# Out-projection of a transformer layer: split fp32r operands, tiles turned two ahead, weights loaded first through ScalarE's queue

**Profiler page.** How to read it: one execution, slowest core, us unless ns; L and a number is a source line. 1 busy time by engine, 2 the same in 40 slices (tenths; PEclk the granted TensorE clock), 3 DMA queues, 4 the chain that set the end, 5 groups by cost and what they waited for, 6 DMA issues and landing times. The chain is left out here.

```text
span 1692.6 us, 25566 instructions
## 1 busy us (share of the span) xinstructions
PE 1441.1 (85%) x9113; PEld 1187.0 (70%) x9113; DVE 1058.2 (63%) x1513; ACT 735.5 (43%) x1266; POOL 581.3 (34%) x844
## 2 busy tenths in 40 slices
PE   4799998987855999999999997799936999999953
PEld 2588887976645889999999986355535877777741
DVE  2678885251554656666666654576456988888736
ACT  4511112231443555554555431222204888787733
POOL 0331121220045776655766400221002444434310
PEclk8899999998766999999999999899956999999986
DMA  9633221102333323223232211711052999999826
GB/s 361 218 112 112 87 63 40 64 26 71 132 91 84 73 60 75 77 69 81 63 77 65 55 42 48 273 63 63 38 239 80 357 375 367 362 351 348 340 79 271
DMA packets 211343, 247.68 MB, mean 146 GB/s; under 512 B 79156, under 2 KB 174232, under 8 KB 198424
## 3 DMA queue, kind: packets, MB, share of 16 engines
q1 hardware_dynamic: 200080, 224.48, 39.2%
q0 software_dynamic: 9664, 17.32, 2.8%
q10 hardware_dynamic: 1480, 4.31, 0.6%
HBM read 212.33 MB, written 51.55 MB: 156 GB/s over the span
## 5 line engine op out<-in xcount | busy, mean ns | idle before, releaser
L639 DVE SCALAR_TENSOR_TENSOR kvr<-zp,convw,kvr 128x1024 f32 (+1 forms) x96 | 142.9, 1489 | 12.2 <-DVE kvr L639 0.3
L544 PE MATMUL psZ<-hl,wh 128*128 128x512 f32 (+1 forms) x376 | 127.8, 340 | 0.0
L1846 PE MATMUL ps6Y<-wo,oT 128*128 128x512 f32 x256 | 114.9, 608 | 3.4 <-issue 2.3
L2328 PE MATMUL ps8G<-whi,hgTh 128*128 128x512 f32 x264 | 108.1, 409 | 0.9 <-DVE wgul L2434 0.9
L2329 PE MATMUL ps8G<-wgul,hgTh 128*128 128x512 f32 x264 | 105.2, 399 | 0.0
L2330 PE MATMUL ps8G<-whi,hgTl 128*128 128x512 f32 x264 | 105.2, 398 | 0.0
L2434 DVE TENSOR_TENSOR wgul<-wgu,whi 128x2048 fp32r<-128x2048 f32 x33 | 75.6, 2292 | 44.1 <-ACT whi L2381 44.1
L1421 DVE COPY_PREDICATED xl<-cst,ps5T 128x256 f32<-128x256 uint32 x120 | 52.9, 440 | 69.2 <-PE ps5T L1221 69.2
L1846 PEld LDWEIGHTS ps6Y<-wo,oT 128*128 128x128 f32 x256 | 49.2, 195 | 63.4 <-issue 62.0
L1221 PE MATMUL ps5T<-inv,lc 128*128 128x128 f32 x480 | 79.3, 289 | 15.8 <-DVE inv L1474 13.0
L2287 POOL COPY is<-idxs 128x1 uint32<-128x1 uint32 x33 | 44.0, 1334 | 137.0 <-ACT yo L2401 137.0
(11 more groups left out here) (389 smaller groups left out, 4329.7 us busy)
## 6 DMA issues: line engine op xcount, KB each, us to landing
wgu<-in_w_gate SPq DMA_DIRECT2D x33, 1024.0 KB, 7.4
wgu<-in_w_up SPq DMA_DIRECT2D x33, 1024.0 KB, 16.0
wd<-in_w_down SPq DMA_DIRECT2D x33, 1024.0 KB, 16.9
wm<-in_w_mod SPq DMA_DIRECT2D x7, 2048.0 KB, 17.9
scratch_low<-lTe SPq DMA_DIRECT2D x40, 256.0 KB, 2.3
lTa<-scratch_low SPq DMA_DIRECT2D x40, 256.0 KB, 2.9
yp<-scratch_ypair SPq DMA_DIRECT2D x16, 512.0 KB, 10.0
wr<-in_w_in SPq DMA_DIRECT2D x15, 512.0 KB, 4.1
```

The source lines that it names most:

```text
L544: pe.matmul(psZ[b][:, q, at:at + n], wh[b][:, k, :], lo, start=False, stop=False)
L639: ins = dve.scalar_tensor_tensor(out=og, in0=src, scalar=w, in1=og, op0=ALU.mult, op1=ALU.add)
L1846: last = pe.matmul(psY[:, n, :], oT[t % 2][:, k, :], wo[:, k, n * 512:(n + 1) * 512], start=(k == 0), stop=(k == KT - 1))
L2328: pe.matmul(psG[h][:, :, :], hgTh[h][:, k, :], whi[h][:, :, k, :], start=(k == 0), stop=False)
```

**Starting point.**

- time, median of 3 runs: 1693.03 us (1690.61 to 1696.93)
- profiled execution: its time, its span: 1694.4 us, 1692.6 us
- the stage of the change: from 1050.9 us on; its last `psY` is read from 1222.9 us
- the eight squares of `psY` (one for each tile) start: 1092.9 us to 1222.9 us, 18.57 us apart in the mean
- TensorE's share of busy time, 1112 to 1223 us: 108.5 of 111.0 us, granted clock 1.00
- VectorE, ScalarE, GpSimd, same stretch: 67.4, 28.7, 17.4 us
- granted clock, 1075 to 1093 us: 0.81
- DMA share, 1075 to 1224 us; 1300 to 1600 us: 0.22; 0.92

**Reference program.**

```python
y = y.reshape(b, t, B_W) * gate                       # B_W = 512, out_b
...
y = jnp.concatenate([out_a, out_b], axis=-1) @ p["w_out"]   # 1024x1024 weights
...
x = x + gate1 * rms_norm(y, g_post1[layer])
h = modulate(rms_norm(x, g_pre2[layer]), shift2, scale2)
grp_logits = h2 @ p["w_router_grp"] + p["b_router_grp"]
exp_logits = h2 @ p["w_router_exp"] + p["b_router_exp"]
```

**Patch.**

`project` now works on operands in fp32r, each float32 operand being split in a high part (the value copied to fp32r) and a low part (the value less its high part). It takes three products: high by high, high by low weight, low by high weight, 48 fp32r matmuls of 512 columns for a tile. ScalarE makes the high part of the weights, VectorE and GpSimd two quarters each of the low part, in the place of `wo`. ScalarE copies the turned tile as its high part `oT`, and VectorE subtracts that from PSUM into `oTl`.

The order changes too. `turn(t + 1)` stands inside `project(t)`, ahead of its k = 5, the gate's matmul is on its own and runs two tiles ahead, and ScalarE's and VectorE's work on a tile's `yin` comes a tile earlier in their loops. `wo` is loaded in four parts by ScalarE's queue, ahead of all else in the stage; `x` comes in four parts of two tiles, each behind the loads of a pair of tiles.

```diff
--- before.py
+++ after.py
@@ -1732,7 +1732,10 @@
         g2row = sb(top, "g2row", [P, D])
         logit = sb(top, "logit", [P, TL, 36])
         with ExitStack() as c6:
+            wo_at = -(-nc.sbuf_base // 32) * 32
             wo = sb(c6, "wo", [P, KT, D])
+            wol = nc.alloc_sbuf_tensor_at("wol", [P, KT, D], F32R, offset=wo_at)
+            woh = sb(c6, "woh", [P, KT, D], F32R)
             sgb = sb(c6, "sgb", [P, NTOK])
             og = sb(c6, "og", [P, BW])
             lnx = sb(c6, "lnx", [P, 2, BW])
@@ -1749,7 +1752,8 @@
             st6 = sb(c6, "st6", [P, 6, 8])
             rs6 = sb(c6, "rs6", [P, TL, 8])
             bs = sb(c6, "bs", [P, TL, 8])
-            oT = [sb(c6, f"oT{i}", [P, KT, P]) for i in range(2)]
+            oT = [sb(c6, f"oT{i}", [P, KT, P], F32R) for i in range(2)]
+            oTl = [sb(c6, f"oTl{i}", [P, KT, P], F32R) for i in range(2)]
             h2 = [sb(c6, f"h2_{i}", [P, D]) for i in range(2)]
             h2T = sb(c6, "h2T", [P, KT, P])
             psA = pb(c6, "ps6A", [P, BW])
@@ -1759,9 +1763,10 @@
             psL = pb(c6, "ps6L", [P, 36])
             S = {n: sem(c6, f"s6_{n}") for n in (
                 "par", "wo", "row", "diag", "rps", "gate", "a", "std1", "var1", "ob", "tr", "oT", "y", "ssq", "std2", "x1a",
-                "x1", "ssq3", "std3", "h2a", "h2", "tr2", "h2T", "lg", "lge", "ch", "bv", "st", "rd", "pch", "sqa", "ysum")}
+                "x1", "ssq3", "std3", "h2a", "h2", "tr2", "h2T", "lg", "lge", "ch", "bv", "st", "rd", "pch", "sqa", "ysum", "oTl", "woh", "wov", "wog")}
+            s_wo = [sem(c6, f"s6_wo{i}") for i in range(4)]
             s_yin = [sem(c6, f"s6_yin{i}") for i in range(2)]
-            s_xin = sem(c6, "s6_xin")
+            s_xin = [sem(c6, f"s6_xin{i}") for i in range(TL // 2)]
             s_st = [sem(c6, f"s6_st{i}") for i in range(2)]
             block = c6.enter_context(nc.Block())
             NPAR = 8
@@ -1782,9 +1787,9 @@
                     rows = slice(t * P, (t + 1) * P)
                     for dst, src in ((yin[t % 2][:, 0, :], "yf"), (yin[t % 2][:, 1, :], "yb"), (oin[t % 2][:, :], "oA")):
                         sp.dma_start(dst, scratch[src][rows, :]).then_inc(s_yin[t % 2], 16)
-                    if t == 1:
-                        sp.dma_start(wo[:, :, :], a["w_out"][0].rearrange("(k p) n -> p k n", p=P)).then_inc(S["wo"], 16)
-                        sp.dma_start(x1[:, :, :], a["x"][0].rearrange("(t p) d -> p t d", p=P)).then_inc(s_xin, 16)
+                    if t % 2:
+                        src = a["x"][0, (t - 1) * P:(t + 1) * P, :].rearrange("(t p) d -> p t d", p=P)
+                        sp.dma_start(x1[:, t - 1:t + 1, :], src).then_inc(s_xin[t // 2], 16)
 
             @block.gpsimd
             def _(gp):
@@ -1804,8 +1809,18 @@
                     gp.wait_ge(S["pch"], t + 2)
                     gp.tensor_tensor(bv[:, :], bv[:, :], lnx[:, 1, :], ALU.add).then_inc(S["bv"], 1)
 
+                def low_weight(i):
+
+                    gp.wait_ge(S["woh"], i + 1)
+                    gp.tensor_tensor(wol[:, 2 * i:2 * i + 2, :], wo[:, 2 * i:2 * i + 2, :], woh[:, 2 * i:2 * i + 2, :].bitcast(F32),
+                                     ALU.subtract).then_inc(S["wog"], 1)
+
                 gp.wait_ge(S["par"], 16 * NPAR)
-                for t in range(TL):
+                bonus(0)
+                low_weight(1)
+                bonus(1)
+                low_weight(3)
+                for t in range(2, TL):
                     bonus(t)
 
             @block.tensor
@@ -1819,14 +1834,16 @@
                               start=True, stop=True).then_inc(S["rps"], 1)
                 pe.wait_ge(S["par"], 16 * NPAR)
 
-                def turn(t):
+                def gate(t):
                     if t:
                         pe.wait_ge(S["ob"], t)
                     pe.matmul(psA[:, :], sgb[:, CTX + t * P:CTX + (t + 1) * P], og[:, :], start=True,
                               stop=True).then_inc(S["gate"], 1)
+
+                def turn(t):
                     pe.wait_ge(s_yin[t % 2], 48 * (t // 2 + 1))
                     if t:
-                        pe.wait_ge(S["oT"], t)
+                        pe.wait_ge(S["oTl"], t)
                     for k in range(4):
                         pe.transpose(psO[:, k, :], oin[t % 2][:, k * P:(k + 1) * P], ident)
                     pe.wait_ge(S["ob"], t + 1)
@@ -1837,14 +1854,26 @@
                 def project(t):
                     pe.wait_ge(S["oT"], t + 1)
                     if t == 0:
-                        pe.wait_ge(S["wo"], 16)
                         pe.wait_ge(S["row"], 8)
                     else:
                         pe.wait_ge(S["x1a"], t)
-                    for n in range(2):
-                        for k in range(KT):
-                            last = pe.matmul(psY[:, n, :], oT[t % 2][:, k, :], wo[:, k, n * 512:(n + 1) * 512],
-                                             start=(k == 0), stop=(k == KT - 1))
+                    for k in range(KT):
+                        if k == 5 and t + 1 < TL:
+                            turn(t + 1)
+                        if t == 0:
+                            if k in (0, 4):
+                                pe.wait_ge(S["wov"], k // 4 + 1)
+                            if k in (2, 6):
+                                pe.wait_ge(S["wog"], (k - 2) // 4 + 1)
+                        if k == 0:
+                            pe.wait_ge(S["oTl"], t + 1)
+                        for n in range(2):
+                            cols = slice(n * 512, (n + 1) * 512)
+                            pe.matmul(psY[:, n, :], oT[t % 2][:, k, :], woh[:, k, cols], start=(k == 0), stop=False)
+                            pe.matmul(psY[:, n, :], oT[t % 2][:, k, :], wol[:, k, cols], start=False, stop=False)
+                        for n in range(2):
+                            cols = slice(n * 512, (n + 1) * 512)
+                            last = pe.matmul(psY[:, n, :], oTl[t % 2][:, k, :], woh[:, k, cols], start=False, stop=(k == KT - 1))
                     last.then_inc(S["y"], 1)
 
                 def turn_h2(t):
@@ -1863,13 +1892,15 @@
                         last = pe.matmul(psL[:, :], h2T[:, k, :], wrt[:, k, :], start=(k == 0), stop=(k == KT - 1))
                     last.then_inc(S["lg"], 1)
 
+                gate(0)
                 turn(0)
+                gate(1)
                 for t in range(TL):
                     project(t)
                     if t:
                         turn_h2(t - 1)
-                    if t + 1 < TL:
-                        turn(t + 1)
+                    if t + 2 < TL:
+                        gate(t + 2)
                     if t:
                         route(t - 1)
                 turn_h2(TL - 1)
@@ -1877,6 +1908,9 @@
 
             @block.scalar
             def _(act):
+                wout = a["w_out"][0].rearrange("(k p) n -> p k n", p=P)
+                for i in range(4):
+                    act.dma_start(wo[:, 2 * i:2 * i + 2, :], wout[:, 2 * i:2 * i + 2, :]).then_inc(s_wo[i], 16)
                 for n in range(8):
                     act.wait_ge(S["rps"], n + 1)
                     dst = (g1row, r2row, s2row, g2row)[n // 2]
@@ -1913,18 +1947,27 @@
                     act.activation(h2T[:, :, :], psH[:, :, :], ACT.Copy).then_inc(S["h2T"], 1)
                     act.dma_start(scratch["h2"][t * P:(t + 1) * P, :], h2[t % 2][:, :]).then_inc(s_st[t % 2], 16)
 
+                def high_weight(i):
+
+                    act.wait_ge(s_wo[i], 16)
+                    act.activation(woh[:, 2 * i:2 * i + 2, :], wo[:, 2 * i:2 * i + 2, :], ACT.Copy).then_inc(S["woh"], 1)
+
                 pre(0)
+                for i in range(4):
+                    high_weight(i)
                 turned(0)
                 pre(1)
+                turned(1)
+                pre(2)
                 for t in range(TL):
                     post(t)
                     if t:
                         feat(t - 1)
-                    if t + 1 < TL:
-                        turned(t + 1)
                     post2(t)
                     if t + 2 < TL:
-                        pre(t + 2)
+                        turned(t + 2)
+                    if t + 3 < TL:
+                        pre(t + 3)
                 feat(TL - 1)
                 for i in range(2):
                     act.wait_ge(s_st[i], 16 * TL // 2)
@@ -1982,8 +2025,8 @@
                                              scalar=rs6[:, t, 2:3], in1=g1row[:, :], op0=ALU.mult,
                                              op1=ALU.mult).then_inc(S["x1a"], 1)
                     dve.wait_ge(S["x1a"], t + 1)
-                    if t == 0:
-                        dve.wait_ge(s_xin, 16)
+                    if t % 2 == 0:
+                        dve.wait_ge(s_xin[t // 2], 16)
                     dve.tensor_tensor(x1[:, t, :], x1[:, t, :], h2[t % 2][:, :], ALU.add).then_inc(S["x1"], 1)
 
```

(30 more changed lines are left out.)

**Estimate beforehand.** TensorE was taken to bound the stage, busy for 108.5 of 111 us. Saving 12 us over seven periods less 3 us at the start gave 9 to 10 us, so 1683.5 us, range 1678 to 1690.

**Outcome.** Run time stayed within half a per cent, up by 0.41%.

The changed kernel takes 1700.43 us (median of 11 runs, 1696.89 to 1707.09) against 1695.53 us for the one before (11 runs). The ratio is 1.0041, with a 95% interval of 1.0027 to 1.0055: some 7 us slower, within the 0.5% that count as the same here, but clear of the noise. The profiled execution took 1704.1 us; its span of 1702.3 us is 9.7 us longer than the one before. That execution is among the longer ones of this kernel, 3.7 us above the median.

What follows compares the result with a forecast made beforehand.

Steps and rivals of the forecast that it cites:

- 12 us saved in the periods: Expert-output projection stage: each tile period falls from 18.57 to 16.8 us, about 1.7 us less, 12 us over seven periods.
- 3 us lost at the start: Start of the stage: split weights and tile 1's turn bring the first psY near 1096 us, 3 us later.
- 2.31 us wait: First projection's wait for the weights wo: loading them earlier was to remove all 2.31 us.
- ScalarE's four copies: Stage start: ScalarE needs 4 x 1.92 us for splitting weights ahead of the first oT.
- GpSimd's slow subtractions: Stage start: GpSimd needs 2 x about 5 us for splitting weights, making tile 1's sum and bonus in between.
- The first result: First psY of the stage: expected near 1096 us, 3 us later than before.
- 4.4 us between projections: Each period: turn_h2, gate, the copy of h2T and the router's 1.87 us stay between projections, about 4.4 us.
- 11.2 us of matmuls: Each projection: 48 fp32r matmuls of 512 columns, 0.23 us apart, take 11.2 us, 2.8 us less than before.
- 1.2 us for the turn inside: Each projection: the next tile's eight transposes, about 1.15 us, move inside and lose their wait for the gated tile.
- the stages run one after another: Whole kernel: what this stage saves comes off the end, 9 to 10 us in sum.
- The way to the other side: Slower case, chance 0.06: lower clock, tile 1's turn and contention delay first psY 20 us; about 1705 us.
- VectorE's longer loop: Periods: 1.2 us more per tile on some 12 us, staying below TensorE; in the slower case it sets the period.

**Why the prediction was wrong.**

The forecast was 1683.5 us, 9 to 10 us faster, from 12 us saved in the periods less 3 us lost at the start. The kernel came out 0.41% slower (0.27 to 0.55%), about 7 us. The step that failed is the start: it lost 15.4 us and not 3, and the largest part of that, 8.3 us, had no term in the sum. The periods saved 8.3 us in the profile after, and 11.5 us in three other traces of the same projections.

- **Main cause: wo loaded first holds up the first tile.** In the prediction the early load of `wo` was only a gain: the projection's 2.31 us wait for it would go. The 4 MB of `wo` and the stage's other first loads share the DMA engines, which moved some 400 GB/s there. Issued first, `wo` delays the arrival of the first tile, on which the whole start hangs: GpSimd's first add on it moved from 12.5 to 20.8 us after the stage's first load. The old kernel with nothing changed but this load took 1.0071 of its time (1.0050 to 1.0091). The changed kernel with this load alone put back took 1.0000 (0.9986 to 1.0014) in place of 1.0041, its first add came at 12.3 us again and its first square at 48.9 us instead of 57.3. That difference is as large as the 7 us by which the change made the kernel slower. The sum lacks the term: in the old trace the tile landed with `wo` behind it, and the prediction put `wo` ahead of it without a price. The Trainium skill says, in "DMA: Bandwidth & Descriptors", section "Queues, rings and completion order", that each DMA engine takes the queues it has work for in turn, packet by packet. The traces agree as far as they go: of the parameters, a 256 KB load issued among the first took 11.0 us to land in the changed kernel and 5.0 us in the old one, and with the router's parameters moved out of its way the tile was issued 2.0 us after the stage's first load and still added only at 18.7 us. Single turns are in no trace; if they are by packets, the queue with the larger packets (4 KB for `wo`, 2 KB for the tile) gets more of the bytes.

- **Splitting at the start costs more than was summed.** The prediction had ScalarE's four copies ahead of the first `oT` and GpSimd's slow subtractions ahead of tile 1, but no term for VectorE's two subtractions, nor for what the two engines do to each other. In the trace of the changed kernel with the load put back, VectorE's first subtraction took 2.28 us and its second, beside GpSimd's, 5.83 us, and GpSimd's add for tile 1, 1.26 us elsewhere, took 3.31 us. From the gated tile to the first projection it became 10.0 us instead of 3.5 us. Without the four subtractions (the second product then reads the high part again) it was 6.4 us, and the first result came 5.2 us sooner. The Trainium skill, "SBUF — State Buffer", section "Who interferes with whom", says that a VectorE instruction with two inputs in SBUF and a GpSimd instruction that reads SBUF exclude each other, and that the later one waits for the end of the first. The trace agrees: VectorE's second subtraction, recorded from 1075.18 us, ended 2.15 us after GpSimd's at 1078.86 us, which is close to its own length. Tile 1 fared worse still: forecast to be gated 38 us after the stage's first load (1089 us), it was gated at 51.1 us. The delayed load is 8.3 us of that; in the rest stands, for one, a VectorE product of 0.69 us elsewhere that took 3.67 us beside GpSimd's second subtraction.

- **The first result.** Forecast at 45 us after the stage's first load, against 41.9 us before, it came at 57.3 us. Of the 12 us missed, 8.3 us are the load and the rest is the start of the new projection: the splitting, the lower clock, the stall for tile 1, and some 1.3 us for which the new order keeps ScalarE at tile 2's square root while the first result is ready.

- **The period held, but for the clock.** The sum was 4.4 us between projections, 11.2 us of matmuls and 1.2 us for the turn inside, 16.8 us. Undisturbed periods take 16.6 us; with unused matmuls in TensorE's gaps five of the seven took 16.57 or 16.58 us. But the granted clock, 1.00 through all seven periods before, fell to 0.93 in the profile after, and the periods in which it stood at 1.2 GHz for a while took 18.1 us, and the last, shorter one 18.8 us instead of 15.7. Before, TensorE's longest wait between projections was 0.4 us in the steady part; now it waits 0.7 to 1.6 us for `h2T`, in the place of the turn, which had moved into the projection, and 3.5 us once, ahead of the second projection. With these gaps filled by unused matmuls the clock stayed at 1.00 and the seven periods took 114.0 us, in two kernels, against 121.8 us in the profile of the change and 118.6 us in three other traces of the same projections. The changed kernel went from 1.0041 (1.0027 to 1.0055) to 1.0019 (1.0004 to 1.0035) of the old one's time. The prediction named the lower clock only for the start. The Trainium skill, "TensorE: Matmul & The Clock Gate", section "A second HAM failure mode: psum-queue depth-cycling", tells of another kernel, in bf16, in which short idle times between groups of matmuls make the clock swing between its two levels; the traces here agree, with 0.93 and 0.96 with the gaps and 1.00 with them filled.

- **Nothing came back later.** That the stages run one after another, so that what this one saves or loses reaches the end, held: with the load put back and the gaps filled the stage was 8.9 us shorter than the old one and the kernel took 0.9953 of its time (0.9936 to 0.9970), 8 us less. That is near the forecast gain, though with fills that the prediction did not have: with the load put back and no fill the kernel was as fast as the old one. What fp32r and the new order save in the periods, the load's place, the splitting and the clock took away.

- **The way to the other side.** The prediction gave 6% to a slower kernel, through the lower clock, the stall at tile 1 and the two engines' contention. All three are there: the first twelve matmuls started 0.43 us apart, which cost 2.2 us, the stall is 1.7 us, and the contention is told above. But the load, which was counted as help, did the most. VectorE's longer loop did not set the period: it was busy for 84.5 of the 121.8 us, and TensorE waited for ScalarE's `h2T`.

Not settled: the old kernel with the load moved lost 7.4 us to its first result in the trace, but 8 to 15 us by the runs (its profiled execution was 2.5 us below its median). And with the load put back the stage was 4.6 us shorter than the old one in its one trace, where the runs say no change within 2.4 us; that profiled execution was 3.8 us below this kernel's median. In the four other kernels in which a part of the change was taken out or TensorE's gaps were filled, the same holds by 1 to 3.5 us: the runs say less gain, or more loss, than the stage in the trace. What makes up this difference is open, so the sizes of the single terms are known to a few microseconds only.

**What to carry to other kernels.**

Before moving a large load to the front, ask which small load the start of the stage hangs on, and count the megabytes that now stand ahead of it at the measured rate; here a queue of its own for the 4 MB did not keep them out of the small load's way. Work that is done only once, at a stage's start, can lie on its path in full, as the splitting did: where VectorE and GpSimd both take part in it, price each subtraction with the wait for the other's (5.83 us, and not 2.28). And when work is moved out of TensorE's gaps into its busy stretches, waits come to light in the gaps, and the granted clock can fall.

**What the runs showed of the hardware that I had not expected.**

- The granted clock fell now and then in periods with waits of 0.7 to 1.6 us: 0.93 from the first square to the last, 0.96 in three other traces, 1.00 with the waits filled. Besides the first period the falls came in other ones in different kernels (the third, sixth and seventh, or the fifth and seventh).
- A load issued 13 us sooner (2.0 us instead of 15.1 us into the stage) was first used only 2.1 us sooner, with 4 MB of a neighbouring queue in flight.
- SyncE's issue of a 2 KB load took 3.55 us before and 10.78 us with `wo` in flight. With that load moved behind the tiles, another issue of SyncE's took 11.4 us, and the kernel's first result came 2.1 us sooner.
